# One more plain body before the one-hot stage, re-spaced row fetches, and the Hb and Gb loads moved to SyncE's queue

## What was changed

J_G goes from 7 to 8, so 8 plain bodies come before the 8 bodies with one-hot steps and none behind them; the last body with steps keeps its gelu results on chip (`keep`), which the plain last body did before. The exponentials of the routing weights move from body 4, chunk 7 to body 6, chunk 5, and the transposes of the routes from chunk 4 to chunk 5 of the last plain body. The fetches are spaced anew: the 44 of the routing part over 42 chunks instead of 34; 6 dot products before the wait for the exponentials and 12 behind it (4 and 20 before); 54 in the first 22 one-hot steps and 64 in the other 26 (2 in each step and 16 behind the stage before). In the V stage the Hb and Gb loads go to SyncE's queue, each group of 4 chunks ahead of its raw tiles, and VectorE's order within a pair of chunks becomes gated product, both low halves, W_lo, then the three row additions.

```diff
--- before.py
+++ after.py
@@ -99,7 +99,7 @@
 HP = P // 2
 LH = NPH // 2
 BODY = RING
-J_G = 7
+J_G = 8
 GT = 8
 V_LAST = 4
 Y_PIECES = ((0, 1), (1, 1), (2, 2), (4, 2), (6, 2))
@@ -111,7 +111,7 @@
 N_VLOW = 4
 LAG = 2
 J_END = J_G + NBLK
-EXP_AT, TURN_TK = 7, 4
+EXP_AT, TURN_TK = 5, 5
 PIECES = 8
 N_TK = 21
 NCAND = 5 * TOPK
@@ -124,9 +124,8 @@
 FETCH_AT = U_WQ2 + RING - 1
 DOT_STEPS = (1, 2, 3, 4, 5, 6, 9, 12, 15, 16, 19)
 DOTS_EARLY = len(DOT_STEPS)
-DOTS_EXP, DOTS_WAIT, DOTS_STEP = 4, 20, 2
-X_TURN = 24
-EXP_BODY = 4
+DOTS_EXP, DOTS_WAIT = 6, 12
+X_TURN = 22
 GG = 2 * GRP
 LAST_ON = NCH - BODY
 OUT_AT = (1, 2, 4, 6, 10, 15, 17, 18)
@@ -226,7 +225,9 @@
 
 def dots_until(i):
 
-    return DOTS_BEFORE + DOTS_STEP * i
+    if i <= X_TURN:
+        return DOTS_BEFORE + (NST - DOTS_BEFORE) * i // X_TURN
+    return NST + NX * (i - X_TURN) // (N_STEP - X_TURN)
 
 
 def row_chunk(s):
@@ -235,12 +236,11 @@
     if d < 0:
         return 0
     if d < NFT * DOTS_EARLY:
-        return 4 + d * 34 // (NFT * DOTS_EARLY)
+        return 5 + d * 42 // (NFT * DOTS_EARLY)
     if s - RG < DOTS_BEFORE:
-        return 38 + (d - NFT * DOTS_EARLY) * 5 // 8
-    if s - RG < dots_until(N_STEP):
-        return J_G * BODY - 1 + (s - RG - DOTS_BEFORE) // DOTS_STEP * BODY // G_BODY
-    return J_END * BODY - 1 + (s - RG - dots_until(N_STEP)) // 3
+        return 48 + (d - NFT * DOTS_EARLY) * 2 // 3
+    i = min(x for x in range(N_STEP) if s - RG < dots_until(x + 1))
+    return J_G * BODY - 1 + i * BODY // G_BODY
 
 
 def acc_slot(j):
@@ -548,6 +548,16 @@
                 sp.dma_start(Gb[b][:, :, :, :].rearrange("e b c t -> e b (c t)"),
                              gd[:, :, bass.ds(s * GG, GG), :].rearrange("b e c t -> e b (c t)")).then_inc(g_in[b], 16)
 
+            def load_group(g, pg, gates=None):
+
+                sp.wait_ge(w_mul, (g - 1) * GRP)
+                sp.dma_start(Hb[pg][:, :, :].rearrange("e c t -> e (c t)"),
+                             hd[bass.ds(g - 2, 1)].rearrange("o e c t -> (o e) (c t)")).then_inc(h_in[pg], 16)
+                if gates is not None:
+                    load_g(*gates)
+                for k in range(GRP):
+                    load(a["v_units"][g * GRP + (k - BODY)], (U_V + k) % RAW, False, g * GRP + (U_V + k - RAW + 1))
+
             for k in range(RAW):
                 load(a["v_units"][LAST_ON + k], (U_V + k) % RAW, False, U_V + k - RAW + 1)
             sp.wait_ge(paired, 1)
@@ -558,9 +568,13 @@
                 load(a["v_units"][LAST_ON + k], (U_V + k) % RAW, False, U_V + k - RAW + 1)
             sp.wait_ge(unit_used, U_V)
             load_g(0, 1)
-            with sp.Fori(BODY // RAW, NCH // RAW) as i:
-                for k in range(RAW):
-                    load(a["v_units"][i * RAW + (k - BODY)], (U_V + k) % RAW, False, i * RAW + (U_V + k - RAW + 1))
+            for b in range(2):
+                sp.wait_ge(h_written[b], 8 * LAST_ON)
+            with sp.Fori(0, (NG - 4) // 4) as i:
+                for b in range(4):
+                    load_group(i * 4 + (2 + b), b % 2, (i * 2 + (1 + b // 2), b // 2) if b % 2 else None)
+            for g in range(NG - 2, NG):
+                load_group(g, g % 2)
 
 
             for k, n in Y_PIECES:
@@ -1131,7 +1145,7 @@
 
                 for b in range(2):
                     for k in range(BODY):
-                        chunk(it * 2 + (J_G + b), k)
+                        chunk(it * 2 + (J_G + b), k, keep=last and b == 1)
                         if first and b == 0 and k == 1:
                             act.wait_ge(paired, 1)
                         if k == 1 and not first:
@@ -1142,7 +1156,7 @@
                             act.activation(gsb[:, b, :, at:at + GT].rearrange("p k u -> p u k"),
                                            ps[:, 2 + 2 * (s % 2):4 + 2 * (s % 2), :].rearrange("p a (u k) -> p (a u) k", k=P),
                                            ACT.Copy).then_inc(b_evac, 1)
-                            if turn and s == (X_TURN - 2) % (2 * G_BODY):
+                            if turn and s == X_TURN % (2 * G_BODY) - 2:
                                 act.wait_ge(dot_done, NST)
                                 act.activation(ps[:, 6:8, :].rearrange("p a b -> p (a b)"), x_rep[:, :], ACT.Copy).then_inc(x_kept, 1)
                         if b == 1 and not last:
@@ -1152,11 +1166,11 @@
 
             for k in range(BODY):
                 chunk(0, k, first=True)
-            with act.Fori(1, EXP_BODY) as j:
+            with act.Fori(1, J_G - 2) as j:
                 for k in range(BODY):
                     chunk(j, k)
             for k in range(BODY):
-                chunk(EXP_BODY, k)
+                chunk(J_G - 2, k)
                 if k == EXP_AT:
                     act.wait_ge(tk, (NFT + 1) * N_TK)
                     for t, cols in ((0, slice(0, NST)), (1, slice(NST, ND))):
@@ -1165,12 +1179,11 @@
                         cols = slice(t * P, (t + 1) * P)
                         last = act.activation(tripB[:, 2, cols], tripB[:, 2, cols], ACT.Exp, scale=rB[:, 1, t:t + 1])
                     last.then_inc(tk_exp, 1)
-            with act.Fori(EXP_BODY + 1, J_G) as j:
-                for k in range(BODY):
-                    chunk(j, k)
+            for k in range(BODY):
+                chunk(J_G - 1, k)
             two_bodies(0, first=True)
             for it in range(1, NBK // 2):
-                two_bodies(it, turn=it == (X_TURN - 2) // (2 * G_BODY))
+                two_bodies(it, turn=it == X_TURN // (2 * G_BODY))
             two_bodies(NBK // 2, last=True)
 
             def w_high(c, slot):
@@ -1179,45 +1192,21 @@
                 act.activation(W_hi[:, slot:slot + 2, :], wb[slot // 2 % 2][:, :, :], ACT.Copy).then_inc(w_hi_done, 2)
 
 
-            for k in range(BODY):
-                chunk(J_END, k, keep=True)
             act.wait_ge(dot_done, ND)
             act.activation(acts[:, :], dots[:, :], ACT.Gelu_apprx_tanh).then_inc(acts_done, 1)
-            def load_h(g, b):
-
-                act.dma_start(Hb[b][:, :, :].rearrange("e c t -> e (c t)"),
-                              hd[bass.ds(g - 2, 1)].rearrange("o e c t -> (o e) (c t)")).then_inc(h_in[b], 16)
-
-            def load_g(s, b):
-
-                act.dma_start(Gb[b][:, :, :, :].rearrange("e b c t -> e b (c t)"),
-                              gd[:, :, bass.ds((s - 1) * GG, GG), :].rearrange("b e c t -> e b (c t)")).then_inc(g_in[b], 16)
-
-            for b in range(2):
-                act.wait_ge(h_written[b], 8 * LAST_ON)
             w_high(0, 0)
             w_high(2, 2)
-            load_h(2, 0)
             w_high(GRP, GRP)
-
-            def v_body(i, g, last=False):
+            def v_body(i):
 
                 for k in range(RING):
                     act.wait_ge(unit_used, i * RING + (U_V - RING + k + 1))
                     high_half(None, U_V + k, i * (16 * RING // RAW) + 16 * ((U_V + k) // RAW + 1))
                     if k % 2:
                         w_high(i * RING + (k - 3), (k - 3) % RING)
-                    if k == 1:
-                        load_h(i * 2 + 1, 1)
-                        if not last:
-                            load_g(i + 1, g)
-                    if k == 5 and not last:
-                        load_h(i * 2 + 2, 0)
-
-            with act.Fori(0, NCH // RING // 2 - 1) as i:
-                for b in range(2):
-                    v_body(i * 2 + (1 + b), b)
-            v_body(NCH // RING - 1, 0, last=True)
+
+            with act.Fori(1, NCH // RING) as i:
+                v_body(i)
             w_high(NCH - 2, RING - 2)
 
 
@@ -1838,8 +1827,6 @@
                 one_hots(i)
                 for s in range(dots_until(i), dots_until(i + 1)):
                     dot(s)
-            for s in range(dots_until(N_STEP), ND):
-                dot(s)
             def unit_low(c):
 
                 dve.wait_ge(hi_ready, U_V + c + 1)
@@ -1903,18 +1890,19 @@
 
             dve.wait_ge(b_prod, N_STEP)
             for p in range(NCH // 2 + LAG):
+                if 2 * p < NCH:
+                    gated(p)
+                for c in (2 * p + 2, 2 * p + 3):
+                    if N_VLOW <= c < NCH:
+                        unit_low(c)
                 if 1 <= p <= NCH // 2:
                     w_low(p - 1)
-                if 2 * p < NCH:
-                    gated(p)
                 i = p - LAG
-                for x in range(2):
-                    if N_VLOW <= 2 * p + 2 + x < NCH:
-                        unit_low(2 * p + 2 + x)
-                    if i >= 0:
-                        combine(2 * i + x)
-                if i >= 0:
-                    x_combine(i)
+                if i < 0:
+                    continue
+                combine(2 * i)
+                combine(2 * i + 1)
+                x_combine(i)
 
 
             for d in range(KT):
@@ -2446,8 +2434,6 @@
             with pe.Fori(1, NBLK // 2 - 1) as it:
                 two_bodies(it)
```

(2 more changed lines are left out.)

## What the kernel has to compute

```python
def peer_block(tok, wq, keys, u, v):
    p = tok.shape[0]
    qr = (tok @ wq).reshape(p, PEER_HEADS, 2, PEER_DQ // 2).astype(jnp.float32)
    s = jnp.einsum('phcd,hckd->phck', qr, keys.astype(jnp.float32))
    top_s, top_i = lax.top_k(s, PEER_TOPK)
    cand = top_s[:, :, 0, :, None] + top_s[:, :, 1, None, :]
    ids = top_i[:, :, 0, :, None] * N_KEYS + top_i[:, :, 1, None, :]
    best, j = lax.top_k(cand.reshape(p, PEER_HEADS, PEER_TOPK * PEER_TOPK), PEER_TOPK)
    eidx = jnp.take_along_axis(ids.reshape(p, PEER_HEADS, PEER_TOPK * PEER_TOPK), j, axis=-1)
    g = jax.nn.softmax(best, axis=-1)
    act = jax.nn.gelu(jnp.einsum('phkd,pd->phk', u[eidx], tok))
    return jnp.einsum('phk,phkd->pd', (g * act).astype(tok.dtype), v[eidx])
```

## Where the time went without the edit

| what | value |
|---|---|
| median of 3 runs | 1912.87 us (1911.21 to 1914.29) |
| the profiled execution's own time | 1914.29 us |
| its span | 1912.6 us |
| granted TensorE clock, mean | 0.981 |
| PE busy | 1822.2 us, 95% |
| DVE busy | 1552.2 us, 81% |
| POOL busy | 1066.6 us, 56% |
| ACT busy | 863.4 us, 45% |
| moved in all | 514.47 MB |
| first gelu of a U chunk | 793.3 us |
| first gated product of the V stage | 1361.8 us |

### Profiler output for the unedited kernel

How to read it: one execution, slowest core, us unless ns; L and a number is a source line. 1 busy time by engine, 2 the same in 40 slices (tenths; PEclk the granted TensorE clock), 3 DMA queues, 4 the chain that set the end, 5 groups by cost and what they waited for, 6 DMA issues and landing times.

```text
span 1912.6 us, 34519 instructions
## 1 busy us (share of the span) xinstructions
PE 1822.2 (95%) x12531; PEld 1207.7 (63%) x12542; DVE 1552.2 (81%) x2938; ACT 863.4 (45%) x1311; POOL 1066.6 (56%) x671
## 2 busy tenths in 40 slices
PE   9999999999998989999879999999899999999996
PEld 7647777777777856565446666666566555655554
DVE  7975666555257588999987999998799999999997
ACT  6444446565445535233234665665333333333331
POOL 2733122212245748678789888788655555555551
PEclk9999999999999989999989999999999999999998
DMA  5632113222454535798899999999999999999993
GB/s 205 216 109 92 56 53 119 93 85 86 145 176 155 178 129 182 216 318 283 273 325 376 369 409 405 405 408 381 379 405 408 405 405 397 408 403 408 402 365 129
DMA packets 164097, 514.47 MB, mean 269 GB/s; under 512 B 18619, under 2 KB 47299, under 8 KB 163467
## 3 DMA queue, kind: packets, MB, share of 16 engines
q1 hardware_dynamic: 57152, 204.54, 30.0%
q0 software_dynamic: 55296, 201.35, 27.9%
q10 hardware_dynamic: 51528, 107.04, 15.1%
HBM read 456.98 MB, written 55.88 MB: 268 GB/s over the span
## 4 chain that ended last, share of the span: by engine, by line
PE 38%; DVE 26%; DMA 21%; issue 9%; ACT 3%; POOL 2%; ACTq 1%; DVEq 0%; POOLq 0%; SPq 0%
PE ps L1961 16%; DMA rows<-in_v_units,rowi 12%; PE ps L2080 10%; DMA hd<-hb 9%; DVE accS L1865 4%; PE ps L1977 3%; DVE w_lo L1848 3%; DVE rows L1717 3%; PE ps L2234 2%; DVE W_lo L1882 2%; POOL rows L654 1%; DVE eq L1703 1%; DVE wb L1899 1%; PE ps L2214 1%; ACT hb L1117 1%
## 5 line engine op out<-in xcount | busy, mean ns | idle before, releaser
L595 POOL TENSOR_TENSOR w_lo<-raw,w_hi 128x1024 bf16<-128x1024 f32 x253 | 553.6, 2193 | 480.7 <-ACT w_hi L719 454.1
L719 ACT ACTIVATE w_hi<-raw 128x1024 bf16<-128x1024 f32 x381 | 398.9, 1053 | 308.9 <-DMA raw<-in_v_units 120.6
L654 POOL DMA_INDIRECT rows<-in_v_units,rowi x192 | 287.3, 1496 | 234.2 <-DVE accS L1865 177.7
L1961 PE MATMUL ps<-h_hi,w_hi 128*128 128x384 bf16 x1024 | 337.3, 329 | 21.3 <-ACT hb L1117 21.0
L2462 PE MATMUL ps<-W_hi,w_hi 128*128 128x384 bf16 x992 | 325.2, 328 | 18.3 <-DVE W_lo L1882 18.2
L1961 PE MATMUL ps<-h_hi,w_lo 128*128 128x384 bf16 x1024 | 336.8, 329 | 0.0
L1961 PE MATMUL ps<-h_lo,w_hi 128*128 128x384 bf16 x1024 | 336.8, 329 | 0.0
L2462 PE MATMUL ps<-W_lo,w_hi 128*128 128x384 bf16 x992 | 325.1, 328 | 0.0
L2462 PE MATMUL ps<-W_hi,w_lo 128*128 128x384 bf16 x992 | 324.8, 327 | 0.0
L1717 DVE CUSTOM_DVE_ANT_0 rows<-rows,ps 128x1024 f32<-128x1024 f32 x192 | 229.7, 1215 | 40.9 <-DMA rows<-in_u_rows,rowi 33.8
L621 POOL DMA_INDIRECT rows<-in_u_rows,rowi x192 | 204.8, 1067 | 95.6 <-DVE dots L1717 51.9
(11 more groups left out here) (469 smaller groups left out, 3456.4 us busy)
## 6 DMA issues: line engine op xcount, KB each, us to landing
raw<-in_u_units SPq DMA_DIRECT2D x128, 512.0 KB
raw<-in_v_units SPq DMA_DIRECT2D x128, 512.0 KB
raw<-in_units SPq DMA_DIRECT2D x123, 512.0 KB
hd<-hb ACTq DMA_DIRECT2D x120, 192.0 KB
Hb<-hd ACTq DMA_DIRECT2D x30, 768.0 KB
gd<-gsb ACTq DMA_DIRECT2D x48, 384.0 KB
Gb<-gd ACTq DMA_DIRECT2D x14, 1152.0 KB
gz<-stage ACTq DMA_DIRECT2D x24, 288.0 KB, 2.1
```

The source lines that it names most:

```text
L595: pool.tensor_tensor(w_lo[:, k % RING, :], raw[:, k % RAW, :], w_hi[:, k % RING, :], ALU.subtract).then_inc(lo_ready, 1)
L654: pool.indirect_dma_start(out=rows[:, (ND + n) % RG, :], out_offset=None, in_=table, in_offset=bass.IndirectOffsetOnAxis(ap=index, axis=0))\
L719: act.activation(w_hi[:, k % RING, :], raw[:, k % RAW, :], ACT.Copy).then_inc(hi_ready, 1)
L1961: last = pe.matmul(ps[:, bank + half, 0:n], w[:, slot, col:col + P], x(k)[:, half * n:(half + 1) * n], start=(k == 0 and w is w_hi and x i ...
```

## On the chip

Run time went up by 0.84%.

| kernel | median us (range) | ratio to before, 95% interval |
|---|---|---|
| before | 1912.04 (1909.64 to 1914.29) | |
| changed | 1928.14 (1925.04 to 1930.96) | 1.0084 (1.006 to 1.0107) |

The profiled execution of the changed kernel took 1934.69 us (span 1933.0) and that of the kernel before 1914.29, so the difference between the two traces is 20.4 us where the medians differ by 16.1.

The account below looks back on a forecast made before the run. The prediction took the one-hot stage as bound by transfers and the V stage as unchanged at 508 us with DMA at 1.02. The first gated product 5 us earlier gave 1912.9 - 5 = 1908 us, range 1893 to 1922.

Parts of the forecast that it names:

- the V stage: V stage: same bytes at 403 GB/s, DMA at 1.02; load queue and VectorE order should hardly change its 508 us.
- The first stretch of the U chunks: U chunks, 900 to 1000 us: 28 us of TensorE time lost; the new spacing should give nearly all back.
- The one-hot stage: After the U chunks: bound by transfers, starts near 1047, lasts 283 + 24 = 307 us, ends near 1354.
- The first gated product: Start of the V stage: a chunk and the 3 us hand-over after the one-hot stage, at 1357, 5 us earlier.
- The U part's gain: U chunks and one-hot stage together: first gated product 5 us earlier, so 5 us off the kernel's time.
- The rival: V stage: loads ahead of raw tiles in one queue, VectorE waits 1 us in each of 15 bodies, 1928 us; slower 0.32.

## Afterwards

### Why the prediction was wrong

**What decided it.** The changed kernel took 1928.1 us, the one before 1912.0. The prediction said 1908 us (1893 to 1922). The step that failed was the V stage: the queue that carries the Hb and Gb loads and the order on VectorE "should hardly change its 508 us". It became 529.3 us from the first to the last gated product. The prediction had argued that the stage moves the same bytes over DMA engines that are full (DMA share 1.02, 403 GB/s), so their assignment to a queue would hardly matter.

**The main cause.** The V stage lost its time because VectorE, and TensorE behind it, waited for raw tiles that stood behind two large loads in the same DMA queue. The Hb load (768 KB) and the Gb load (1152 KB), 2.0 MB together, now stand ahead of a raw V tile (512 KB) in SyncE's queue, once in 8 chunks. In the stall that the trace shows near 1533 us ScalarE could start that tile's high half (its rounded copy for TensorE) only 16.1 us after the tile's issue. Only four raw slots exist. A slot comes free when VectorE has made the low half of the tile in it, and the next tile for that slot was issued at 1515.98 us, 14.4 us before VectorE wanted it (two pairs of chunks at 7.92 us, less the 1.2 us of the low half and the issue). The high half takes ScalarE another 1.1 us. So 16.1 + 1.1 - 14.4 leaves 2.8 us, and VectorE stood idle 2.7. In each of the ten bodies of 8 chunks from 1464 to 1775 us there is one such wait of 2.1 to 3.0 us, all waits of this kind between 1380 and 1870 us sum to 34.8 us, and the time that TensorE's products waited for VectorE's W_lo rose from 13.1 to 30.3 us.

Two changes show that it is the place in the queue. With only these loads put back on ScalarE's queue the kernel took 1910.8 us (ratio to before 1.0000, 0.999 to 1.0011). With the loads left on SyncE's queue, and only the Gb load moved behind the first two of its group's four raw tiles, it took 1911.3 us (1.0003, 0.9989 to 1.0017). So neither the bytes nor the number of busy queues costs the time, but what stands ahead of the tile that is needed next. The Trainium skill, page "DMA: Bandwidth & Descriptors", section "Queues, rings and completion order", says that on each DMA engine descriptors are consumed in ring order, and that the engine goes round-robin between the queue rows that have work. The trace agrees: between 1515 and 1532 us SyncE's queue moved 3.5 MB and GpSimd's row fetches 3.0 MB, so that behind 2.0 MB in its own queue a raw tile was 16.1 us on its way; with the 2.0 MB in another queue VectorE had no such wait.

**Why a full DMA system did not protect the stage.** It was not full any more. While VectorE waited, the DMA engines went on at 410 to 414 GB/s with what was queued. Some 9 us after it went on, the rate fell: 338 and 339 GB/s in the two stretches from 1542 to 1550 us. That four raw slots and six row slots were then too few to keep the engines busy, because no slot had come free during the stall, is a reading of the trace and was not tried by a run. It was no single case: of 122 stretches of 4 us from 1380 to 1868 us, 25 had under 360 GB/s, where the kernel before had 9 and the kernel with the loads back on ScalarE's queue 6. Windows of 4 us of the changed kernel, columns as on the profile's page of windows (TensorE, its weight loads, VectorE, ScalarE, GpSimd, then granted clock, DMA share, GB/s):

```profile
1522.00:1526.00 4.00, 4.00 (x26) 2.27 (x24) 4.00 (x6) 0.84 (x1) 2.14 (x2) 1.00 1.04 395
...
1530.00:1534.00 4.00, 3.67 (x23) 1.99 (x21) 1.27 (x3) 1.58 (x2) 1.23 (x2) 1.00 1.03 410
1534.00:1538.00 4.00, 1.29 (x5) 0.62 (x6) 3.77 (x5) 2.32 (x3) 0.00 (x0) 0.71 1.02 414
1538.00:1542.00 4.00, 4.00 (x14) 1.93 (x13) 3.96 (x5) 1.53 (x2) 3.27 (x3) 0.50 1.03 410
1542.00:1546.00 4.00, 4.00 (x25) 2.34 (x23) 3.96 (x5) 1.42 (x2) 1.38 (x1) 0.94 0.93 338
1546.00:1550.00 4.00, 4.00 (x27) 2.39 (x25) 3.96 (x5) 1.62 (x2) 3.36 (x3) 1.00 0.93 339
```

**The order on VectorE is the second part, and only together with the first.** With the old order put back and the loads left ahead of the raw tiles, the kernel took 1916.4 us (1.0043, 1.0017 to 1.0068). By that ratio it is 8 us over the kernel before, where the changed kernel is 16 us over; by the medians it is 6 us over. So half of the loss or more is not there in the old order. With the loads out of the way the two orders take the same time (1910.8 and 1910.3 us). Two things in the order were tried singly, with the loads left in place. With W_lo (the low half of the gated product, which TensorE needs next) ahead of the raw tiles' low halves instead of behind them the kernel took 1919.2 us; there W_lo no longer stands behind a low half that waits for a tile. With the row additions spread between the low halves instead of in a burst it took 1914.3 us. There a pair takes 7.79 us instead of 7.92, and 63 pairs of 0.13 us are 8 us, but GpSimd's row fetches are spread by it as well. Each alone leaves 8 and 3 us of the 16, so their shares overlap. How they split, and what part the spread fetches have, stays open. The slower pace alone is no loss: the kernel with only the Gb load moved keeps it (7.91 us a pair) and took 1911.3 us.

**The accounts agree.** From the first to the last gated product VectorE was busy 478.4 of 508 us before and 484.8 of 529 us in the changed kernel. So of the 21 us by which the V stage grew in these two traces, 14.6 us are idle time of VectorE, and 6.4 us are more busy time, the slower pairs. Columns as above, before and changed:

```profile
1362.00:1870.00 508.00, 489.74 (x2976) 289.63 (x2975) 478.36 (x497) 179.90 (x187) 276.97 (x184) 0.99 1.01 396
```

```profile
1360.00:1889.00 529.00, 494.81 (x2957) 287.58 (x2956) 484.78 (x496) 178.52 (x186) 272.86 (x185) 0.98 0.99 381
```

(The two medians are 16 us apart; the profiled execution of the changed kernel took 1934.7 us, that of the kernel before 1914.3.)

**The first stretch of the U chunks: right.** The prediction said that nearly all of 28 us of lost TensorE time would come back there. Between 900 and 1000 us TensorE made 618 products where it had made 449; the one-hot stage started at 1048.0 us, forecast 1047.

**The one-hot stage: right in kind, 2 us short.** It was forecast at 307 us, with the transfers as its only bound. It lasted 309.2 us (1048.0 to 1357.2), at 407 GB/s between 1050 and 1330 us, and 307.6 to 310.3 us in the other runs, which all have the same U part. TensorE also waited 13.7 us in 10 places for VectorE's one-hots between 1046 and 1350 us, which the list of the kernel before does not have. The first gated product came at 1359.9 us, forecast 1357; in the other runs it came at 1355.9 to 1360.2.

**The U part's gain is too small to be seen in the time.** The prediction booked it as 5 us. With only the U part of the change in place the kernel took 1910.3 us, ratio 0.9997 (0.9985 to 1.0009), that is from 2.9 us faster to 1.7 slower; 5 us is outside of that. Its first gated product came 2.5 us earlier than before, its V stage took the same 508.6 us (508.4 before), and its profiled execution was 2.2 us shorter. So 2.5 us, half of what was booked, fits the traces, and the times can neither show nor exclude it. At the hand-over to the V stage VectorE now has the last one-hots and dots, and GpSimd issues no row fetch until they are done (a wait of 7.3 us). Here are the windows from 1340 to 1360 us, before and U part alone:

```profile
1340.00:1360.00 20.00, 20.00 (x125) 12.05 (x124) 11.06 (x18) 6.01 (x9) 16.98 (x13) 1.00 1.03 405
```

```profile
1340.00:1360.00 20.00, 15.71 (x117) 10.03 (x118) 18.00 (x26) 9.32 (x8) 8.64 (x9) 0.91 0.61 206
```

DMA moves 206 GB/s there instead of 405, 4 MB less in 20 us. But these bytes had been moved before: from 793 to 1360 us both kernels moved the same amount (202.5 MB, 202.1 before), so the idle DMA leaves no debt to the V stage.

**The rival was the true case.** The prediction named as its strongest way to slower that the Hb and Gb loads stand ahead of the raw tiles in one queue and VectorE waits for the tiles once in eight chunks, 1928 us, and gave slower a chance of 0.32. The place and the period of the wait were right; that its 1928 us is the measured time is luck. It put 1 us on each of 15 bodies, with nothing won before. The stalls were 2 to 3 us and the pairs were slower as well, while VectorE no longer waited for rows (24.7 us before).

### What to carry to other kernels

When two streams share one DMA queue, count the bytes that can stand ahead of the transfer needed next, divide by the rate that the queue gets, and compare with the lead that the ring of slots gives, not with the mean bandwidth: here 2.0 MB ahead of a tile with 14.4 us of lead, in a queue that moved 206 GB/s beside another, made the kernel 16 us slower, and with one of the two loads two places later in the same queue nothing was lost. "Same bytes, saturated DMA" is no proof of "same time": the V stage's mean fell from 398 to 386 GB/s with the same bytes to move. A stage with little slack (here VectorE was busy 95% and TensorE 97% of the time before, with DMA full) turns late tiles into time when they come on top; 13.8 us of waits for tiles were free where they only took the place of the waits for rows. The order of instructions on the engine that waits matters then as well: here the loss was 16 us with one order and 8 with the other.

### What the hardware showed that was not expected

- A raw tile of 0.52 MB issued behind Hb and Gb was 16.1 us on its way, while the core's DMA engines together moved 383 GB/s (1515 to 1532 us), 55% of their time for SyncE's queue and 45% for the row fetches. The median from issue to landing for the V stage's raw tiles was 8.9 us, for Gb 13.9 us.
- After the stall at 1533 us TensorE's granted clock was 0.71 and then 0.50, the lower level of 1.2 GHz, in two windows of 4 us, after TensorE had stood idle for 3.0 us. 14 products fit in 4 us instead of 26. With VectorE's old order TensorE idled 2.8 us at the same kind of stall (until 1534.4 us), and the clock stayed at 1.00. The length of the gap does not decide it: in the changed kernel a gap of 2.2 us (until 1432.7 us) was followed by a window at 0.66. Of 122 windows of 4 us in the V stage the clock was below 0.8 in four in the changed kernel, in one in the kernel before, in none in the old order, and in two with the Gb load moved, which lost no time.
- The same eight operations of a pair took VectorE 7.79 us when the row additions stood between the low halves, and 7.92 us when the two additions to accS came back to back. In this kernel an addition waits for the semaphore of the addition before it. One that follows directly on another starts 1.31 to 1.32 us after it (accS on accS, and accX on accS), while a low half starts 1.20 us after an addition; the burst has two such pairs, the spread order one. Whether the wait or the kind of instruction makes this 0.12 us was not tried.
